# Keys of seven tiles turned by VectorE in 32x32 blocks instead of on TensorE

**Profile.** How to read it: one execution, slowest core, us unless ns; L and a number is a source line. 1 busy time by engine, 2 the same in 40 slices (tenths; PEclk the granted TensorE clock), 3 DMA queues, 4 the chain that set the end, 5 groups by cost and what they waited for, 6 DMA issues and landing times.

```text
span 212.5 us, 3851 instructions; the slowest of 8 cores (209.5 to 212.5 us)
## 1 busy us (share of the span) xinstructions
PE 202.8 (95%) x1551; PEld 193.0 (91%) x1551; DVE 115.3 (54%) x274; ACT 89.2 (42%) x168; POOL 14.2 (7%) x28
## 2 busy tenths in 40 slices
PE   8489999999999999999999999999998999999992
PEld 8489999999999999999999999999956787889991
DVE  0178649616436225695615720186946889674341
ACT  2275827465324333433434331931276363333400
POOL 3000700000000000000000002003000000001141
PEclk9969999999999999999999999999999999999999
DMA  5999795899995554254253232993989200300002
GB/s 89 261 355 320 230 312 184 247 268 324 305 305 214 201 149 147 56 190 160 90 201 99 99 103 52 265 359 113 290 318 279 118 5 0 98 4 0 3 26 82
DMA packets 12722, 36.75 MB, mean 173 GB/s; under 512 B 1696, under 2 KB 3872, under 8 KB 12576
## 3 DMA queue, kind: packets, MB, share of 16 engines
q1 hardware_dynamic: 12704, 36.51, 54.6%
HBM read 35.14 MB, written 1.37 MB: 172 GB/s over the span
## 4 chain that ended last, share of the span: by engine, by line
PE 91%; DMA 4%; DVE 2%; ACT 1%; SPq 0%; POOLq 0%; issue 0%
PE ps L1165 21%; PE ps L1124 15%; PE ps L1126 14%; PE ps L1125 14%; PE ps L1371 7%; DMA xr<-in_x_tiles 4%; PE ps L1356 4%; PE ps L1319 4%; PE ps L1303 2%; PE ps L1305 2%; PE ps L1304 2%; PE ps L1155 2%; PE ps L1253 1%; PE ps L1268 1%; DVE pt_s L1066 1%; PE ps L1337 0%
## 5 line engine op out<-in xcount | busy, mean ns | idle before, releaser
L1124 PE MATMUL ps<-w_hi,xh 128*128 128x320 f32 (+1 forms) x192 | 64.0, 334 | 3.5 <-DVE xh L796 3.0
L1125 PE MATMUL ps<-w_lo,xh 128*128 128x320 f32 (+1 forms) x192 | 61.9, 322 | 0.0
L1126 PE MATMUL ps<-w_hi,xh 128*128 128x320 f32 (+1 forms) x192 | 61.8, 322 | 0.0
L1124 PEld LDWEIGHTS ps<-w_hi,xh 128*128 128x128 f32 x192 | 36.6, 191 | 4.0 <-issue 3.1
L1125 PEld LDWEIGHTS ps<-w_lo,xh 128*128 128x128 f32 x192 | 36.7, 191 | 0.0
L1126 PEld LDWEIGHTS ps<-w_hi,xh 128*128 128x128 f32 x192 | 36.6, 190 | 0.0
L1165 PE MATMUL ps<-ho,ring 128*128 128x138 f32 (+1 forms) x240 | 30.4, 281 | 0.0
L1165 PEld LDWEIGHTS ps<-ho,ring 128*128 128x128 f32 x240 | 29.7, 189 | 0.0
L1165 PE MATMUL ps<-ho,w_raw 128*128 128x138 f32 (+1 forms) x144 | 18.5, 281 | 0.0
L1165 PEld LDWEIGHTS ps<-ho,w_raw 128*128 128x128 f32 x144 | 18.0, 189 | 0.0
L801 DVE SCALAR_TENSOR_TENSOR w_lo<-w_raw,small_f,w_hi 128x1032 fp32r<-128x1032 f32 (+2 forms) x9 | 11.2, 1250 | 12.0 <-ACT w_hi L529 12.0
(11 more groups left out here) (181 smaller groups left out, 262.5 us busy)
## 6 DMA issues: line engine op xcount, KB each, us to landing
ring<-in_w_blocks SPq DMA_DIRECT2D x20, 512.0 KB, 6.2
w_raw<-in_w_blocks SPq DMA_DIRECT2D x12, 512.0 KB, 6.1
w_raw<-in_w_kvf SPq DMA_DIRECT2D x8, 516.0 KB, 10.1
xt<-in_x_rows SPq DMA_DIRECT2D x8, 512.0 KB, 4.5
xr<-in_x_tiles SPq DMA_DIRECT2D x6, 512.0 KB, 6.0
ckt<-in_cached_kt SPq DMA_DIRECT2D x2, 1024.0 KB, 10.4
cv<-in_cached_v SPq DMA_DIRECT2D x1, 2048.0 KB, 11.8
xr<-in_x_tiles SPq DMA_DIRECT2D x2, 384.0 KB, 9.7
```

Of the source, the lines that this page charges most:

```text
L1124: pe.matmul(out, a_hi, b_hi_, start=first, stop=False)
L1125: pe.matmul(out, a_hi, b_lo_, start=False, stop=False)
L1126: return pe.matmul(out, a_lo, b_hi_, start=False, stop=last)
```

**Starting point.**

- median of 3 runs: 213.84 us (213.18 to 214.24)
- the profiled execution: 214.3 us, span 212.5 us (cores 209.5 to 212.5)
- granted TensorE clock, means of the cores: 0.992 to 1.000 of full speed
- PE busy: 202.8 us, 95% of the span
- DVE (VectorE) busy: 115.3 us, 54%
- ACT (ScalarE) busy: 89.2 us, 42%
- PE in the chain that ended last: 91%; L1165, the own blocks, 21%; L1155, `turn_k`, 2%
- L586, the casts to `kt` (ACT): 16 casts, mean 579 ns, two per tile
- L842, `kt_low` (DVE): 16 operations, mean 689 ns, two per tile
- L826, the products of `k_norm` (DVE): 491 ns and 348 ns
- L820, the reciprocal before them (DVE): 202 ns

**Computes.**

```python
h = rmsnorm(x, norm_g)                 # x: 1024 prompt frames and 64 sample frames, 1024 wide
q, k, v, g_a, f_pre, cb, cc, ch, g_c = jnp.split(h @ w_in, SPLIT_POINTS, axis=-1)
k = rmsnorm(k.reshape(b, n, N_HEADS, HEAD_DIM), k_g)          # 8 heads of 64
s = jnp.einsum('bqhd,bkhd->bhqk', q, k) * HEAD_DIM ** -0.5    # needs k with d on partitions
```

**Patch.** Tiles 0 to 6 are turned by VectorE: 16 transposes of 32x32 blocks per tile, each covering 32 partitions and four blocks, from `kn` into a side buffer `k_side` in SBUF. The order of VectorE's work gets a `k_turn` in each stage; TensorE keeps `turn_k` for tile 7 alone. `kt_high` and `kt_low` read `k_side` in place of bank 5. The side buffer shares memory with `y_out`, so the load of the residual into `y_out` waits for `kt_low` of tile 6.

```diff
+        y_at = spot[0]
         y_out = put("y_out", [P, NOUT, YC], F32)
+        k_side = region(y_at, spot[0])[0]("k_side", [P, CJ, P], F32)
...
+        def turned_keys(p):
+
+            return ps[:, 5, :].rearrange("p (j n) -> p j n", j=CJ) if p == LAST else k_side[:, :, :]
...
+            sp.wait_ge(kt_low_made, LAST)
             sp.dma_start(y_out[:, :, :], x_own[:, :, HALO:HALO + YC]).then_inc(residual_loaded, 16)
...
             def kt_high(p):
-                bank = ps[:, 5, :].rearrange("p (j n) -> p j n", j=CJ)
+                bank = turned_keys(p)
...
             def k_norm(p):
-                if p >= 2:
-                    dve.wait_ge(k_turned, p - 1)
...
+            def k_turn(p):
+
+                dve.wait_ge(k_taken, 2 * p + 2)
+                if p:
+                    dve.wait_ge(kt_low_made, p)
+                keys = kn[:, p % 2, :].rearrange("p (j n) -> p j n", j=CJ)
+                for i in range(0, P, Q32):
+                    for d in range(0, P, Q32):
+                        ins = dve.transpose(k_side[d:d + Q32, :, i:i + Q32], keys[i:i + Q32, :, d:d + Q32])
+                ins.then_inc(k_turned, 1)
+
             def kt_low(p):
-                bank = ps[:, 5, :].rearrange("p (j n) -> p j n", j=CJ)
+                bank = turned_keys(p)
...
             k_norm(1)
+            k_turn(0)
             take_block(0)
             take_block(1)
...
             for p in range(2, LAST):
                 b = OWN_AT[p][0]
                 if p == 2:
                     kt_low(0)
                     take_block(b)
                     x_low(3)
                     k_sum(p)
                     take_block(b + 1)
+                    k_turn(1)
                     kt_low(1)
...
                 take_block(b + 2)
+                k_turn(p)
...
         def _(pe):
             def turn_k(p):
-                if p == 0:
-                    pe.wait_ge(vf_taken, 2)
-                    pe.wait_ge(consts_loaded, 32)
-                else:
-                    pe.wait_ge(kt_low_made, p)
+                pe.wait_ge(consts_loaded, 32)
                 pe.wait_ge(k_taken, 2 * p + 2)
...
             for p in range(2, LAST):
                 chunk_whole(p, 0)
                 own(b)
-                turn_k(0 if p == 2 else p - 1)
                 chunk_whole(p, 1)
                 own(b + 1)
-                if p == 2:
-                    turn_k(1)
                 chunk_whole(p, 2)
                 own(b + 2)
...
             chunk_whole(LAST, 2)
             own(17)
-            turn_k(LAST - 1)
```

More of the change, by code:

```diff
@@ L71 @@
 QUAD = 32
+Q32 = 32
 MASKS = P + NS + P
```

**Predicted.** The prediction took TensorE to bound the kernel through all these stages; seven turns saved (-3.15 us) plus a new wait in stage 2 (+2.8 us) gave -0.35 us, or 213.5 us, range 211.4 to 216.2.

**Effect.** The edit cost 1.3% of the run time.

| | before | after |
|---|---|---|
| median | 213.89 us (213.18 to 214.24, 4 runs) | 216.48 us (216.19 to 216.93, 4 runs) |
| ratio after / before | | 1.0127, 95% interval 1.0095 to 1.0159 |
| span of the profiled execution | 212.5 us | 214.4 us (cores 210.8 to 214.4) |
| DVE busy | 115.3 us | 147.8 us |
| PE waits for `kn`, the keys of tile 2, which VectorE writes behind the turn of tile 1 | none | 5.1 us on the slowest core, 2.8 to 4.0 on the others |

The forecast was 213.5 us, in a range up to 216.2: the change is slower by 1.3%, outside the range.

The account below looks back on a forecast made before the run.

Parts of the forecast that it names:

- Seven turns off TensorE: TensorE, tiles 0 to 6: each turn removed saves 0.45 us, all on the path, -3.15 us in all.
- In stages 3 to 6 the transposes: VectorE, stages 3 to 6: transposes fall behind the third own block; TensorE has over 5 us of work, so no wait.
- In stage 2 TensorE will wait: Stage 2, tile 1: first product at 59.4 instead of about 55.1, TensorE wants it at 56.6, so it waits 2.8 us.
- A transpose costs 0.20 us: VectorE, 16 transposes per tile: each priced like one more back-to-back copy of 138 columns, 0.20 us, so 3.2 us per tile.
- The clock: TensorE after the new idle: clock 0.50 for 3 to 4 us, some 2 us more, 215.4; slower by over 0.5%: 0.31.

**Why the prediction was wrong.**

The main cause of the slowdown: the 16 transposes of tile 1, 5.04 us in a row, stand in VectorE's program order ahead of the operations that free TensorE's next PSUM bank, and with them, in series, 1.31 us in which VectorE stands for ScalarE's casts and the 1.39 us of `kt_low(1)`. So TensorE idles for 2.8 to 5.1 us once, and comes back to half its clock, which costs some 2.3 us more. With tile 1 alone given back to TensorE the kernel took 210.97 us, 1.3% less than before the change. With all seven tiles on VectorE and only the order of one stage altered (the turn of tile 1 earlier, `kt_low(1)` behind the keys of tile 2) it took 211.54, 1.0% less.

Point by point:

- *Seven turns off TensorE are worth 0.45 us each, 3.15 in all.* This held. Six of them gone, with no wait, gave a ratio of 0.9869 to the kernel before, 2.8 us, against 2.7 expected (the interval is 1.9 to 3.8).
- *In stages 3 to 6 the transposes fall where nothing waits for them.* Right: after the change TensorE waits for `kn` once, and that is ahead of stage 3. The reordered kernel carries the same 148 us of VectorE work and is faster than the one before.
- *In stage 2 TensorE will wait, since the turn, two casts and `kt_low(1)` now lie in series ahead of the next keys.* Right in place and mechanism; its length was not (next point). VectorE turned tile 1 from 52.50 to 57.5, stood for the cast, and made the keys at 60.51.
- *A transpose costs 0.20 us, as one more copy of 138 columns does, so 3.2 us per tile.* This is the first of two steps that failed. It took 0.315, and a tile 5.04 us. The price was borrowed from another operation in another form, and copies of the very form of these transposes took 0.23. The forecast of a 2.8 us wait was read from the slowest core, and there it was 5.1: the keys came at 61.1 where 59.4 was forecast, and TensorE was ready at 56.0 instead of 56.6. On four of the other cores the wait was 3.8 us; VectorE idled less for the x tile there (0.85 to 1.1 us against 2.4).
- *The clock: "if the new idle stretch of about 3 us brings that again", some 2 us more.* This is the second step that failed, and the larger: the term was priced about right but left out of the sum and used as the rival only. The clock fell to 0.50 on all eight cores. Filling the wait with 17 matmuls that nothing uses kept it at 1.00 and gave 214.04 us; by the ratios to the kernel before, 1.0127 and 1.0020, that is 2.3 us less (1.3 to 3.2), and leaves the time about where it was without the change. The trace of the kernel before held more on this than the slowest core, which idled 2.98 us. On core 3 the clock fell after 2.12 us of idling and, a little later, 0.56 us; on core 6 it stayed at 1.00 after 1.76 and 0.57 us. A forecast wait of 2.8 us lay with the two cores where it fell. Core 3 of the kernel before, then core 6:

```profile
9.44 0.38 PE L1124 MATMUL ps<-w_hi,xh 128*128 128x320 f32 x1 [2.12 <-DVE xh L796]
12.00:14.00 2.00, 2.00 (x9) 2.00 (x8) 2.00 (x2) 0.61 (x2) 0.00 (x0) 0.50 0.98 349
```

```profile
10.10 0.38 PE L1124 MATMUL ps<-w_hi,xh 128*128 128x320 f32 x1 [1.76 <-DVE xh L796]
12.00:14.00 2.00, 2.00 (x15) 2.00 (x14) 1.70 (x2) 1.10 (x2) 0.00 (x0) 1.00 1.03 343
```

The Trainium skill, "TensorE: Matmul & The Clock Gate", section "What's actually happening", has the same two levels, 1.2 GHz after idling and 2.4 GHz when busy; the traces here agree, at 0.50 and 1.00.

Put together with the measured terms, for a middle core: -3.15 + 3.8 + 2.3 = +2.95 us, where the ratio gives +2.7 (1.0127 of 213.9). The forecast had -3.15 + 2.8 = -0.35. Of the difference, 1.0 us is the longer wait and 2.3 us the clock. The sum sets a middle core beside a ratio of the slowest ones, so it is right to some tenths of a microsecond only.

On the choice of engine itself: one turn of a tile's keys holds TensorE for 0.45 us and VectorE for 5.04. The Trainium skill, "VectorE: DVE Perf Modes", section "The three transpose paths", says that VectorE turns 32x32 blocks only. Its section "Rules for kernel authors" advises TensorE for a 128x128 turn where PSUM will do as the destination. Counted as work, 5.04 against 0.45 us agrees with that advice; yet these runs show that the dearer engine wins where it has the time to spare, by 1.0% with all seven tiles.

Not tried: other shapes of the transpose instruction, tile 1 at any third place, and either half of the reordering alone.

**What to carry to other kernels.**

Moving work from the bound engine to one with idle time saves its full price only if each piece goes into a gap that lies behind whatever the bound engine waits for next; look at the one stage with an odd order, since one badly placed piece of seven cost more here than the other six brought. When a forecast contains a new idle stretch of TensorE about as long as one that is already followed by a halved clock in the trace, on whichever core, put the clock into the sum, not into the risks. Take the price of an instruction from the same operation in the same form; where the trace has none, give the term a wide bound and see what the sum does at its upper end.

**What the hardware showed that was not expected.**

- A 32x128 transpose of 4-byte elements on VectorE takes 0.303 us (0.315 from start to start), a copy between the same places 0.218 (0.23).
- The casts on ScalarE took 616 ns reading the side buffer in SBUF and 579 from PSUM.
- The length of one idle stretch doesn't alone tell whether the clock falls. In the kernel with copies waits of 2.7 and 2.8 us were followed by a clock of 0.50 and two of 2.6 us were not; but at the start of the kernel before the clock fell on core 3 after stretches of 2.12 and 0.56 us.
- With tile 1 alone on VectorE, four of the eight cores (2 to 5) of the profiled execution had a granted clock of 0.81 from about 67 us to the end, and their spans were 235.8 to 237.2 us against 213.3 to 218.4 on the others. This came in all four executions of that kernel, once in four of the one with 34 matmuls, and once in eleven of the one with copies (cores 0 to 3 both times), and in none of the 26 of the kernel before that ran beside them. The Trainium skill, "TensorE: Matmul & The Clock Gate", section "Seeing it yourself", tells of a limit of 13/16 of the full clock that holds a whole die under load; the level agrees (0.81), but the cores concerned in this execution were two of each die. No run here shows why the wait makes it likelier.
